# A feed-forward down projection as seven block products instead of eight, in a one-core Trainium2 kernel

## The chip, the cores and the metric

The kernel runs on one core of a Trainium2 chip. The metric is the device time of one execution in microseconds. The engines are named as the profile names them: PE is TensorE (matmuls; PEld are its weight loads), DVE is VectorE, ACT is ScalarE, POOL is GpSimd, SP is SyncE, which here only issues DMAs. A semaphore orders work between engines.

## The reference

Two transformer blocks over 1024 tokens of width 1024, in float32. The first block runs twice and mixes a gated linear attention (GLA) with a differential attention; the second mixes latent attention, a short convolution and a state-space branch, and ends in the feed-forward part that the change is about:

```python
for l in range(DEPTH):                       # DEPTH = 2, first block
    h = rms_norm(x, norm_g[l]) * (1.0 + scale[:, None]) + shift[:, None]
    proj = h @ w_in[l]
    gq, gk, gv, glr, gz, dq, dk, dv, dz = split_columns(proj)
    ...                                      # GLA branch, differential branch (dq, dk, dv, dz)
    x = x + gate[:, None] * (concat(o_gla, o_diff) @ w_out[l])
...                                          # second block: mixers, then
h = rms_norm_2(x, norm_ffn_pre)
u = causal_dwconv(h @ ffn_w_up, ffn_conv_w) + ffn_conv_b     # 1024 x 5632, width 3
gate, up = split(u, 2)                                       # 2816 features each
x = x + rms_norm_2((silu(gate) * up) @ ffn_w_down, norm_ffn_post)   # 2816 -> 1024
```

Below, "features" are the 2816 rows of silu(gate) * up, stored with features on partitions: 22 chunks of 128 features by 1024 tokens.

## The kernel before

**Matmuls in three parts.** Every float32 operand x is split into a high part (rounded, made by an ACT copy) and a low part (x minus high, a subtraction made by POOL or DVE), and each product is hi·hi + hi·lo + lo·hi: three matmuls of 128 x 128 by 128 x 512.

**Stages.** Two layers of GLA, differential projection, attention and output projection; the second block's mixers; then `stage_ffn`: three plain up chunks, 19 iterations of the up projection by seven block products (a Strassen-Winograd scheme, table `WINOGRAD`; weights in four sums s1 to s4, normalised activations in four sums t1 to t4), and the down projection.

**Differential projection** (`stage_diff_project`, once in each layer, through the generic `stage_project`). Its jobs are half-depth weight tiles of 128 x 2048: z first half, z second half, q first half, q second half, k first half; k's second half is loaded and split by `keys_and_norm`. SP loads tile t into the one staging buffer `difp_raw` (L704) when the low part of tile t−1 has been made; ACT makes the high part (L756), POOL the low part (L787, 4.6 us). ACT's program order matters: the high part of k's first half stands ahead of the eight evictions of q (square L1566, copy L1567), and after these come the high parts of k's second half (L1699), whose low parts POOL makes in two pieces (L1625). PE's `keys` waits for the first of these pieces within its first token tile. DVE has only the reductions L1578 here.

**Up loop.** In iteration s, DVE's program order is: the add q2 (L4498, PSUM plus SBUF), the feature product of the chunk before (L4478), the four weight sums of the next iteration (L4490 to L4495), the adds e and c22 (L4498), the add c21, a three-tap convolution in PSUM (L4462, L4464, L4467), the add c12, a three-tap convolution in `ffn_sg`. PE's product 3 of each iteration waits for that iteration's q2, and q2 stands behind the whole row of the iteration before in DVE's queue. POOL makes the low parts of the seven weight operands of the next iteration (`low`, L4139). At the loop's end it also makes the low parts of the first features for the down projection (L4144). A chunk of features goes to DRAM (`hid`, 512 KB) when it is made.

**Down projection.** Tokens by 1024 outputs, in two passes over the 22 feature chunks (first all tokens' first 512, then the others), each step 4 token tiles x 2 output halves x 3 matmuls: 44 x 24 = 1056 matmuls (L4231). A step needs 128 x 512 features (256 KB, split by ACT and POOL) and, where the weight isn't kept, 128 x 1024 weights (512 KB, split by ACT and POOL or DVE).

The lines of the up loop that the change enters, on DVE:

```python
add(u_half(1, 1), u_half(1, 0), s, 1, s_e)
dve.wait_ge(s_e, s + 1)
add(u_half(1, 1), u_half(1, 1), s, 2, s_c22)
dve.wait_ge(s_prod, NPROD * s + 6)
add(u_half(1, 0), u_half(1, 0), s, 1, s_c21)
```

Of the kernel before, what the change touches and what calls it, by code (L numbers as in the profile page):

```python
# [23 lines left out]
P = 128  # L24
S = 1024
# [1518 lines left out]
def stage_diff_project(nc, m, jobs, qk, ssq, z, mix, base, block, start):  # L1544
# [9 lines left out]
    def setup(ctx, q):  # L1554
        q.sq = ctx.enter_context(m.tensor("difp_sq", [P, 2, DIFF_W], F32))

# [18 lines left out]
    def dve_unit(dve, q, g, job, u, psum):  # L1575
# [6 lines left out]
                  act_before=act_after_first, block=block,  # L1582
# [2278 lines left out]

def ffn_up_job(w_up, j):
    return Job(("up", j), [wtile(w_up, P * j, P), wtile(w_up, FFN + P * j, P)], KC, 2 * P, "F",
               spread=(j == 0))
# [51 lines left out]

class DownOperands:


    FIRST, LAST, SLOTS, HIDS, STAGED, POOLED = 3, 6, 14, 12, 4, 6  # L3920

    def __init__(self, up, w_down, hid):
        self.up, self.w_down, self.hid = up, w_down, hid
        self.loads = NSTEP - self.SLOTS

    def chunk(self, k):

        return k if k < NF else NSTEP - 1 - k

    def loaded(self, n):  # L3930

        return n if n < NF else self.loads - 1 - n

    def weight(self, c):

        return [t[:, 2 * (c % 2):2 * (c % 2) + 2, :] for t in self.up.tokens(WINOGRAD[c % self.SLOTS // 2][1])]

    def hidden(self, k):

        k %= self.HIDS  # L3940
        return [t[:, k, :] for t in self.up.tokens("b12")] if k < 4 else self.up.slot(ALLPROD - 8 + k - 4)

    def staged_w(self, n):
        b = n % self.STAGED
        return self.up.raw[:, b // 2, D * (b % 2):D * (b % 2) + D].rearrange("p (h n) -> p h n", h=2)

    def staged_h(self, k):
        return self.up.sums[:, NWINO % 2, k % self.STAGED, :]

    def steps(self):  # L3950

        f, l = self.FIRST, self.LAST
        for a in (0, NF):
            yield list(range(a, a + f)), (2, 0, 1, 3) if a == 0 else (0, 1, 2, 3), False
            for k in range(a + f, a + NF - l):
                yield [k], (0, 1, 2, 3), False
            yield list(range(a + NF - l, a + NF)), (0, 1, 2, 3), True


def stage_ffn(nc, m, w_up, w_down, hid, fcols, w_post, out, xres, block, opening):  # L3960
# [6 lines left out]
    with ExitStack() as ctx:  # L3967
        (s_ev, s_std, s_prod, s_hi, s_lo, s_plo, s_first, s_tsum, s_thi, s_tlo, s_sum, s_pad, s_tap, s_conv, s_silu, s_f, s_st,
         s_q1, s_c11, s_q2, s_e, s_c22, s_c21, s_c12) = semaphores(
            nc, ctx, m, "ffn", "ev std prod hi lo plo first tsum thi tlo sum pad tap conv silu f st q1 c11 q2 e c22 c21 c12")  # L3970
        s_raw = semaphores(nc, ctx, m, "ffn", "raw0 raw1")
        s_hraw, s_wraw = (semaphores(nc, ctx, m, "down", " ".join(f"{n}{b}" for b in range(DownOperands.STAGED)))
                          for n in ("hraw", "wraw"))
        s_x, s_out = (semaphores(nc, ctx, m, "postf", " ".join(f"{n}{b}" for b in range(3))) for n in ("x", "out"))
        (s_hhi, s_hlo, s_whi, s_wlo, s_wlov, s_step, s_fin, s_sq, s_act, s_r, s_t, s_new, s_w) = semaphores(
            nc, ctx, m, "down", "hhi hlo whi wlo wlov step fin sq act r t new w")
# [5 lines left out]
        raw, sums = sb("raw", [P, 2, KC * WCOLS]), sb("sums", [P, 2, 4, 512])  # L3982
        t_hi, t_lo = sb("t_hi", [P, 4, 4, 512], F32R), sb("t_lo", [P, 4, 4, 512], F32R)
        f, sg, u = sb("f", [P, S]), sb("sg", [P, S]), sb("u", [P, 2, pad + S])
# [3 lines left out]
        down = DownOperands(op, w_down, hid)  # L3988
        halves = [slice(0, 512), slice(512, 1024)]
        t_post, junk = [sums[:, (NWINO - 1) % 2, 2 * b:2 * b + 2, :].rearrange("p a n -> p (a n)") for b in range(2)]  # L3990
        rows = [u[:, 0, 0:D], u[:, 1, 0:D], f[:, :]]

        def tap(j, k, up):
            c = 2 * NF * k + NF * up + j
            return fcols[:, c:c + 1]
# [36 lines left out]
        def _(sp):  # L4032
# [12 lines left out]
            def store(j):  # L4045
                sp.wait_ge(s_f, j + 1)
                sp.dma_start(hid[P * j:P * j + P, :], f[:, :]).then_inc(s_st, 16)

            def load_hidden(k):
                if k >= down.STAGED:  # L4050
                    sp.wait_ge(s_hlo, k - down.STAGED + 1)
                else:
                    sp.wait_ge(s_lo, NPROD * (NWINO - 1))
                c, half = down.chunk(k), k // NF
                sp.wait_ge(s_st, 16 * (c + 1 if half == 0 else NF))
                sp.dma_start(down.staged_h(k), hid[P * c:P * c + P, halves[half]]).then_inc(s_hraw[k % down.STAGED], 16)

            def load_weight(n):
                if n >= down.STAGED:
                    last = n - down.STAGED  # L4060
                    if last < down.POOLED:
                        sp.wait_ge(s_wlo, last + 1)
                    else:
                        sp.wait_ge(s_wlov, last - down.POOLED + 1)
                else:
                    done = NWINO - 2 + n // 2
                    sp.wait_ge(s_lo, NPROD * done + 6)
                    sp.wait_ge(s_sum, 4 * (done + 1))
                c = down.loaded(n)
                sp.dma_start(down.staged_w(n).rearrange("p h n -> p (h n)"),  # L4070
                             w_down[P * c:P * c + P, :]).then_inc(s_wraw[n % down.STAGED], 16)

            def load_row(i):
                if i >= 3:
                    sp.wait_ge(s_out[i % 3], 16 * (i // 3))
                sp.dma_start(rows[i % 3], xres[P * i:P * i + P, :]).then_inc(s_x[i % 3], 16)

            def store_row(i):
                sp.wait_ge(s_new, i + 1)
                sp.dma_start(out[P * i:P * i + P, :], rows[i % 3]).then_inc(s_out[i % 3], 16)  # L4080
# [9 lines left out]
            for j in range(PLAIN, NF - 1):  # L4090
                store(j - 1)
                if j + 3 < NF:
                    load(j + 3)
            for n in range(2):
                load_weight(n)
            for k in range(4):
                load_hidden(k)
            for n in range(2, 4):
                load_weight(n)
            store(NF - 2)  # L4100
            for k in range(4, 8):
                load_hidden(k)
                load_weight(k)
            store(NF - 1)
            sp.dma_start(sg[:, :], w_post).then_inc(s_w, 16)
            load_row(0)
            load_row(1)
            for k in range(8, NSTEP):
                load_hidden(k)
                if k < NF:  # L4110
                    load_weight(k)
                if k == 12:
                    sp.wait_ge(s_st, 16 * NF)
                    load_row(2)
                if k == 31:
                    for i in range(3):
                        store_row(i)
                        load_row(i + 3)
                    store_row(3)
                    load_row(6)  # L4120
                if k >= 35 and k - 35 + NF < down.loads:
                    load_weight(k - 35 + NF)
            store_row(4)
            load_row(7)
            for i in range(5, NT - 1):
                store_row(i)
            i = NT - 1
            for half in range(2):
                sp.wait_ge(s_new, NT + half)
                sp.dma_start(out[P * i:P * i + P, halves[half]], rows[i % 3][:, halves[half]]).then_inc(s_out[i % 3], 16)  # L4130
            for b in range(3):
                sp.wait_ge(s_out[b], 16 * (len(range(b, NT, 3)) + (b == i % 3)))

        @block.gpsimd
        def _(pool):
# [5 lines left out]
            def hidden_low(k):  # L4141
                pool.wait_ge(s_hhi, k + 1)
                hi, lo = down.hidden(k)
                pool.tensor_tensor(lo, down.staged_h(k), hi.bitcast(F32), ALU.subtract).then_inc(s_hlo, 1)  # L4144

            def weight_low(n):
                pool.wait_ge(s_whi, n + 1)
                hi, lo = down.weight(down.loaded(n))
                pool.tensor_tensor(lo, down.staged_w(n), hi.bitcast(F32), ALU.subtract).then_inc(s_wlo, 1)
# [3 lines left out]
            for k in range(4):  # L4153
                hidden_low(k)
            for n in range(down.POOLED):
                weight_low(n)
            for k in range(4, NSTEP):
                hidden_low(k)

        @block.tensor  # L4160
        def _(pe):
# [57 lines left out]
            def bank_free(i):  # L4219
                if i == 3:  # L4220
                    pe.wait_ge(s_f, NF)
                    return
# [12 lines left out]
            def ready(k):  # L4235
                pe.wait_ge(s_hlo, k + 1)
                n = k if k < NF else k - down.SLOTS
                if n < NF and k >= NF:
                    return
# [525 lines left out]
```

## Time and profile before

| | us |
|---|---|
| three runs | 2383.88, 2387.17, 2389.91 |
| median | 2387.17 |
| the profiled execution | 2386.57 |
| its span | 2384.8 |
| PE busy | 2317.7 (97%) |
| DVE, ACT, POOL busy | 1259.8 (53%), 1063.5 (45%), 601.8 (25%) |
| up loop: first product to last | 1777.1 to 2139.6 |
| down projection: first matmul to last | 2140.02 to 2379.39 |

The profile is one execution. All times in it are counted from the start of the span. "Busy" is the share of the span in which an engine works. A chain of waits is the work that ended last, followed backwards; a timeline lists instructions in order with the idle time before them and what ended it. A matmul's recorded duration (0.389 us) is longer than the distance to the next one (0.2267 us), since they are pipelined: what a run of matmuls costs is read from their starts.

### The profile page before, as it was taken

What the parts mean: (1) busy time and instruction counts of PE and PEld (TensorE: products, weight loads), DVE (VectorE), ACT (ScalarE), POOL (GpSimd) and SP (SyncE); (2) the same over time, 40 slices, a digit from 0 to 9 for tenths busy, and PEclk for the clock granted to TensorE, in tenths of its full rate; (3) what the DMA queues carried; (4) which work ended last, traced back from release to release, by engine and by line L of the source; (5) the groups of instructions that cost most, each with busy time, mean ns of one, the idle gap of its engine ahead of it and who ended that gap; (6) DMA issues with size and microseconds to landing.
All of it is one profiled execution on the core that took longest, in us unless ns stands there. A gap on an engine that the chain in (4) does not pass through costs nothing. (4 is left out here: it accounts for less than half of the span.)

```text
span 2384.8 us, 33134 instructions
## 1 busy us (share of the span) xinstructions
PE 2317.7 (97%) x12824; PEld 1890.1 (79%) x12824; DVE 1259.8 (53%) x1772; ACT 1063.5 (45%) x2262; POOL 601.8 (25%) x415
## 2 busy tenths in 40 slices
PE   7999999899999999999999999999999999999999
PEld 4887787778887787778888887677888888888887
DVE  5955205875544502795550466550787777774121
ACT  5444333773535323684434454553653333334221
POOL 2200110332310021132421130112214444465130
PEclk9999999999999999999999999999999999999999
DMA  7432110113212120103211100003222222237231
GB/s 255 150 125 71 36 53 1 37 49 128 71 47 88 36 71 18 36 1 124 89 53 30 58 1 10 19 10 140 98 81 80 80 80 88 90 133 250 86 132 45
DMA packets 139073, 181.87 MB, mean 76 GB/s; under 512 B 8700, under 2 KB 102307, under 8 KB 138917
## 3 DMA queue, kind: packets, MB, share of 16 engines
q1 hardware_dynamic: 137877, 179.74, 22.2%
q8 instruction: 103, 1.69, 0.3%
q14 instruction: 53, 0.43, 0.1%
q10 hardware_dynamic: 1040, 0.00, 0.0%
HBM read 151.41 MB, written 28.31 MB: 75 GB/s over the span
## 5 line engine op out<-in xcount | busy, mean ns | idle before, releaser
L856 PE MATMUL ps<-w_hi,hT_hi 128*128 128x512 f32 (+1 forms) x384 | 142.2, 370 | 2.1 <-PEq L4649 1.0
L856 PE MATMUL ps<-w_lo,hT_hi 128*128 128x512 f32 (+1 forms) x384 | 142.1, 370 | 0.0
L856 PE MATMUL ps<-w_hi,hT_lo 128*128 128x512 f32 (+1 forms) x384 | 142.1, 370 | 0.0
L856 PE MATMUL ps<-hT_hi,w_hi 128*128 128x512 f32 x360 | 140.5, 390 | 0.0
L4139 POOL TENSOR_TENSOR w_lo<-ffn_sums,w_hi 128x512 fp32r<-128x512 f32 x76 | 96.8, 1298 | 171.8 <-ACT w_hi L4321 171.8
L856 PE MATMUL ps<-hT_lo,w_hi 128*128 128x512 f32 x360 | 140.1, 389 | 0.0
L787 POOL TENSOR_TENSOR w_lo<-difp_raw,w_hi 128x2048 fp32r<-128x2048 f32 x8 | 36.8, 4604 | 386.0 <-ACT w_hi L756 386.0
L856 PE MATMUL ps<-hT_hi,w_lo 128*128 128x512 f32 x328 | 127.7, 389 | 0.0
L4189 PE MATMUL ps<-ffn_t_hi,w_hi 128*128 128x512 f32 x304 | 118.4, 389 | 0.7 <-DVE ffn_u L4498 0.7
L4189 PE MATMUL ps<-ffn_t_hi,w_lo 128*128 128x512 f32 x304 | 118.3, 389 | 0.0
L4189 PE MATMUL ps<-ffn_t_lo,w_hi 128*128 128x512 f32 x304 | 118.3, 389 | 0.0
L2235 PE MATMUL ps<-w_hi,hT_hi 128*128 128x512 f32 x288 | 114.1, 396 | 1.0 <-PEq L4660 0.6
L2235 PE MATMUL ps<-w_hi,hT_lo 128*128 128x512 f32 x288 | 112.3, 390 | 0.0
L2235 PE MATMUL ps<-w_lo,hT_hi 128*128 128x512 f32 x288 | 112.1, 389 | 0.0
L1225 PE MATMUL ps<-w_hi,hT_hi 128*128 128x512 f32 x256 | 106.5, 416 | 1.2 <-PEq L4649 1.2
L4498 DVE TENSOR_TENSOR ffn_u<-ffn_u,ps 128x512 f32<-128x512 f32 x95 | 65.0, 685 | 80.4 <-PE ps L4189 77.4
L932 DVE SCALAR_TENSOR_TENSOR glap_cv<-glap_u,cols,glap_cv 128x1024 f32<-128x1024 f32 x48 | 78.7, 1639 | 42.5 <-ACT glap_cv L909 41.4
L1225 PE MATMUL ps<-w_hi,hT_lo 128*128 128x512 f32 x256 | 100.1, 391 | 0.0
L1225 PE MATMUL ps<-w_lo,hT_hi 128*128 128x512 f32 x256 | 99.4, 390 | 0.0
L1578 DVE TENSOR_REDUCE qk_ssq<-difp_sq 128x8 f32<-128x512 f32 x16 | 11.0, 686 | 167.1 <-ACT difp_sq L1566 167.1
L1941 ACT ACTIVATE big<-ps,att_nb 128x640 f32<-128x640 f32 (+7 forms) x128 | 94.4, 748 | 7.6 <-DVE att_nb L1928 7.2
L1928 DVE TENSOR_REDUCE att_nb<-ps 128x1 f32<-128x640 f32 (+7 forms) x88 | 86.4, 1022 | 16.5 <-PE ps L1918 16.5
(576 smaller groups left out, 6483.6 us busy)
## 6 DMA issues: line engine op xcount, KB each, us to landing
ffn_raw<-in_ffn_w_up SPq DMA_DIRECT2D x40, 512.0 KB, 4.6
mix_gla<-in_w_ada SPq DMA_DIRECT2D x32, 512.0 KB, 3.5
ffn_raw<-in_ffn_w_down SPq DMA_DIRECT2D x30, 512.0 KB, 4.7
xres<-big SPq DMA_DIRECT2D x24, 512.0 KB, 2.6
hid<-ffn_f SPq DMA_DIRECT2D x22, 512.0 KB, 2.6
ffn_sums<-hid SPq DMA_DIRECT2D x44, 256.0 KB, 3.8
glap_raw<-in_w_in SPq DMA_DIRECT2D x10, 1024.0 KB, 5.4
difp_raw<-in_w_in SPq DMA_DIRECT2D x10, 1024.0 KB, 5.0
```

What stands on the lines that cost most here:

```text
L787: pool.tensor_tensor(m.w_lo[:, b, 0:w], raw[:, 0:w], m.w_hi[:, b, 0:w].bitcast(F32), ALU.subtract).then_inc(s_lo, 1)
L856: mm = nc.tensor.matmul(out, l, r, start=(job.part != 1 and c == 0 and k == 0), stop=(job.evac and c == job.chunks - 1 and k == len(pairs) ...
L932: ins = nc.vector.scalar_tensor_tensor(out=cv, in0=u[:, j:j + S], scalar=self.tap_col(n, j), in1=cv, op0=ALU.mult, op1=ALU.add)
L1225: mm = nc.tensor.matmul(out, (m.hT_lo if k == 2 else m.hT_hi)[:, lc, toks], (lo if k == 1 else hi)[:, c, :], start=(opens and (c, k) == or ...
L1578: nc.vector.tensor_reduce(ssq[:, i, 0:G], groups(q.sq[:, i % 2, :]), AX_X, ALU.add).then_inc(q.extra["sum"], 1)
L1928: self.nc.vector.tensor_reduce(self.nb[:, n % 4, mp, 0:nh], self.s_of(n, mp), AX_X, ALU.max, negate=True).then_inc(self.s_neg, 1)
L1941: ins = self.nc.scalar.activation(self.p_of(n, mp)[:, k, :], self.s_of(n, mp)[:, k, :], ACT.Exp, bias=self.nb[:, b, mp, k:k + 1], accum_ou ...
L2235: mm = nc.tensor.matmul(out, l, r, start=(first and c == 0 and n == 0), stop=(last and c == KC // 2 - 1 and n == 2))
L4139: pool.tensor_tensor(lo, op.source(n), hi.bitcast(F32), ALU.subtract).then_inc(s_lo, 1)
L4189: mm = nc.tensor.matmul(ps[:, bank(s, acc), :], l[:, c, :], r_[:, c, :], start=(first and c == 0 and i == 0), stop=(c == 3 and i == 2), sk ...
L4498: nc.vector.tensor_tensor(dst, left, ps[:, bank(s, k), :], ALU.add).then_inc(signal, 1)
```

## The change

**Down projection.** The 22 chunks are paired (chunk j goes to row `j//2 + 11*(j%2)`), so that features and weights form 2 x 2 blocks: two halves of the features' chunks by two token halves (left operand), two halves of the feature chunks by two output halves (right operand). Seven block products (table `DOWN`) of 11 steps take the place of eight: 77 steps x 4 token tiles x 3 = 924 matmuls. Each step loads a left and a right operand of 128 x 512 (256 KB each). Results are combined on DVE and moved out of PSUM by ACT between products; the closing normalisation is rearranged.

**Feature sums.** Four of the left operands are sums of feature blocks. DVE makes them in the up loop, four `tensor_tensor` of 128 x 512 with both inputs in SBUF for each pair of chunks, in every odd iteration between the adds c22 and c21, the first pair at s = 0; SP stores them to DRAM (1 MB a pair). POOL's low parts of the up loop do not wait for them. The features' buffer is doubled.

**Weight sums.** Four of the right operands are sums of blocks of `ffn_w_down`. They do not depend on data and are made in the two differential projections: class `PartSums`, in "moves" of two 512 KB loads, four chained DVE subtractions of 128 x 512 and one 1 MB store, through one buffer. Layer 0 has six moves, layer 1 five. SP issues two moves after each of the first three weight loads, and within a move SP waits for the store before, and for the sums.

**The first low parts** of the down projection (features and weights) now start behind the last iteration's work on ACT; POOL no longer makes four feature low parts within the last iteration.

```diff
+class PartSums:
+    def move(self, sp, n):
+        k = self.ks[n]
+        if n:
+            sp.wait_ge(self.s_store, 16 * n)
+        for i in range(2):
+            c = k + FFN // P // 2 * i
+            sp.dma_start(self.buf[:, 2 * i:2 * i + 2, :],
+                         self.w_down[P * c:P * c + P, :].rearrange("p (h n) -> p h n", h=2)).then_inc(self.s_load, 16)
+        sp.wait_ge(self.s_sum, 4 * (n + 1))
+        sp.dma_start(self.wsum[P * k:P * k + P, :].rearrange("p (s n) -> p s n", n=512),
+                     self.buf[:, :, :]).then_inc(self.s_store, 16)
...
+    def sums(self, dve, n):
+        b11, b12, b21, b22 = (self.buf[:, i, :] for i in range(4))
+        dve.wait_ge(self.s_load, 32 * (n + 1))
+        dve.tensor_tensor(b11, b12, b11, ALU.subtract).then_inc(self.s_sum, 1)
+        dve.wait_ge(self.s_sum, 4 * n + 1)
+        dve.tensor_tensor(b12, b22, b12, ALU.subtract).then_inc(self.s_sum, 1)
...
+    def sp_job(sp, q, t):
+        for n in range(2 * t - 2, 2 * t):
+            if 0 <= n < len(parts.ks):
+                parts.move(sp, n)
+
+    def dve_before(dve, q):
+        for n in range(len(parts.ks)):
+            parts.sums(dve, n)
...
+DOWN = (("a11", "b11", 0, True), ("s2", "t2", 1, True), ("a12", "b21", 0, False), ("s3", "t3", 1, False),
+        ("s1", "t1", 0, True), ("a22", "t4", 1, False), ("s4", "b22", 0, False))
+NK = NF // 2
+NDOWN = NPROD * NK
...
+            for n in range(NK, NDOWN):
+                load_left(n)
+                load_right(n)
...
             for n in range(ALLPROD):
                 low(n)
-            for k in range(4):
-                hidden_low(k)
             for n in range(down.POOLED):
-                weight_low(n)
-            for k in range(4, NSTEP):
-                hidden_low(k)
+                left_low(n)
+                right_low(n)
+            for n in range(down.POOLED, NDOWN):
+                left_low(n)
...
+            for n in range(NDOWN - down.LAST):
+                ready(n)
+                for i in range(4):
+                    if n % NK == 0:
+                        bank_free(n // NK, i)
+                    mm = step(n, i)
+                mm.then_inc(s_step, 1)
...
             for s in range(NWINO):
-                if s == NWINO - 1:
-                    for k in range(4):
-                        hidden_high(k)
                 q1(s)
...
+            def feature_sums(q):
+                a11, a21, a12, a22 = (f[:, c, h] for c in range(2) for h in halves)
+                s1, s2, s3, s4 = (down.feature_sums(q)[:, k, :] for k in range(4))
+                dve.wait_ge(s_f, 2 * q + 2)
+                if q:
+                    dve.wait_ge(s_fst, 16 * q)
+                nc.vector.tensor_tensor(s1, a21, a22, ALU.add).then_inc(s_fsum, 1)
+                nc.vector.tensor_tensor(s3, a11, a21, ALU.subtract).then_inc(s_fsum, 1)
...
                 add(u_half(0, 1), u_half(1, 0), s, 1, s_q2)
+                if s == 0:
+                    feature_sums(0)
                 feature(j - 1)
...
                 add(u_half(1, 1), u_half(1, 1), s, 2, s_c22)
+                if s % 2:
+                    feature_sums((s + 1) // 2)
                 dve.wait_ge(s_prod, NPROD * s + 6)
                 add(u_half(1, 0), u_half(1, 0), s, 1, s_c21)
...
             feature(NF - 1)
-            for n in range(down.POOLED, NF):
-                weight_low(n)
+            feature_sums(NK - 1)
+            for n in range(down.POOLED, NDOWN):
+                right_low(n)
+                if n == 2 * NK - 1 + down.AHEAD:
+                    dve.wait_ge(s_y21, 4)
+                    combine(1, y12, y21, s_y12)
...
+            for i in range(4):
+                dve.wait_ge(s_fin, i + 1)
+                nc.vector.tensor_tensor(y12[:, i, :], y12[:, i, :], ps[:, down.BANKS[0][i], :], ALU.add).then_inc(s_y12, 1)
+                dve.wait_ge(s_y12, 4 + i + 1)
+                weigh(down.scaled(4 + i), y12[:, i, :], 1)
+                finish(4 + i, (y11[:, i, :], down.scaled(4 + i)), 12 + i + 1)
```

What SP issues in the differential projection of layer 0, before (-) and now (+). `difp_raw` is the staging buffer of the projection's weight tiles, `parts` the buffer of the moves, `wsum` their place in DRAM; the four loads that stood in a row are those of z's second half, q's two halves and k's first half:

```order
-L704 DMA difp_raw<-in_w_in 128x4x512 x4
-L1615 UNCONDITIONAL_BRANCH
-L704 DMA difp_raw<-in_w_in 128x4x512
...
+L704 DMA difp_raw<-in_w_in 128x4x512
+L1561 DMA parts<-in_ffn_w_down 128x1024 x2
+L1564 DMA wsum<-parts 128x2048
+L1561 DMA parts<-in_ffn_w_down 128x1024 x2
+L1564 DMA wsum<-parts 128x2048
+L704 DMA difp_raw<-in_w_in 128x4x512
```

The pair of moves stands three times between the tile loads of layer 0 (in layer 1 the third time only one move), and the load of k's first half comes behind the last of them.

What DVE runs in an odd iteration of the up loop, now: the four weight sums (L4612 to L4617, before L4490 to L4495), the adds e and c22 (L4620, before L4498), the four feature sums into `hT_raw`, then the add c21 and the convolution in PSUM:

```order
L4612 TENSOR_TENSOR ffn_sums<-ffn_raw 128x512
L4613 TENSOR_TENSOR ffn_sums<-ffn_raw 128x512
L4615 TENSOR_TENSOR ffn_sums<-ffn_sums,ffn_raw 128x512
L4617 TENSOR_TENSOR ffn_sums<-ffn_raw,ffn_sums 128x512
L4620 TENSOR_TENSOR ffn_u<-ffn_u,ps 128x512 x2
L4628 TENSOR_TENSOR hT_raw<-ffn_f 128x512
L4629 TENSOR_TENSOR hT_raw<-ffn_f 128x512
L4631 TENSOR_TENSOR hT_raw<-hT_raw,ffn_f 128x512
L4633 TENSOR_TENSOR hT_raw<-ffn_f,hT_raw 128x512
L4620 TENSOR_TENSOR ffn_u<-ffn_u,ps 128x512
L4582 TENSOR_SCALAR ps<-ffn_u,fcols 128x1024
```

and before, in every iteration:

```order
L4493 TENSOR_TENSOR ffn_sums<-ffn_sums,ffn_raw 128x512
L4495 TENSOR_TENSOR ffn_sums<-ffn_raw,ffn_sums 128x512
L4498 TENSOR_TENSOR ffn_u<-ffn_u,ps 128x512 x3
L4462 TENSOR_SCALAR ps<-ffn_u,fcols 128x1024
L4464 SCALAR_TENSOR_TENSOR ps<-ffn_u,fcols,ps 128x1024
```

The three adds e, c22 and c21 stood together; the four sums now stand between the second and the third of them.

## Rows read from the trace of the kernel before

**Rows 1.** The page's head: span, busy time, and the DMA rate in 40 slices.

```profile
span 2384.8 us, 33134 instructions
PE 2317.7 (97%) x12824; PEld 1890.1 (79%) x12824; DVE 1259.8 (53%) x1772; ACT 1063.5 (45%) x2262; POOL 601.8 (25%) x415
GB/s 255 150 125 71 36 53 1 37 49 128 71 47 88 36 71 18 36 1 124 89 53 30 58 1 10 19 10 140 98 81 80 80 80 88 90 133 250 86 132 45
```

**Rows 2.** The chain that ended last, its end: start us, us, what.

```profile
2140.02 239.37 PE ps L4231 x1056
```

**Rows 3.** DVE timeline, up iteration 13: start, us, what, [idle before <-releaser].

```profile
2033.32 0.68 DVE L4490 TENSOR_TENSOR ffn_sums<-ffn_raw 128x512 f32<-128x512 f32 x1
...
2035.85 1.40 DVE L4498 TENSOR_TENSOR ffn_u<-ffn_u,ps 128x512 f32<-128x512 f32 x2
2041.15 0.69 DVE L4498 TENSOR_TENSOR ffn_u<-ffn_u,ps 128x512 f32<-128x512 f32 x1 [3.90 <-PE ps L4189]
...
2050.08 0.69 DVE L4498 TENSOR_TENSOR ffn_u<-ffn_u,ps 128x512 f32<-128x512 f32 x1
```

**Rows 4.** PE timeline, up iteration 18, product 3.

```profile
2128.83 0.50 PE L4189 MATMUL ps<-ffn_t_hi,w_hi 128*128 128x512 f32 x1 [0.68 <-DVE ffn_u L4498]
```

**Rows 5.** POOL timeline, up iteration 13.

```profile
2036.74 3.81 POOL L4139 TENSOR_TENSOR w_lo<-ffn_sums,w_hi 128x512 fp32r<-128x512 f32 x3 [9.91 <-ACT w_hi L4321]
2040.49 2.56 POOL L4139 TENSOR_TENSOR w_lo<-ffn_raw,w_hi 128x512 fp32r<-128x512 f32 x2
2042.98 1.32 POOL L4139 TENSOR_TENSOR w_lo<-ffn_sums,w_hi 128x512 fp32r<-128x512 f32 x1
```

**Rows 6.** DVE timelines at 52, 1247 and 2124 us, both inputs in SBUF.

```profile
52.47 2.27 DVE L614 TENSOR_TENSOR w_lo<-open_wraw,w_hi 128x512 fp32r<-128x512 f32 x2
...
1247.07 8.15 DVE L932 SCALAR_TENSOR_TENSOR mixp_cv<-mixp_u,bcols,mixp_cv 128x1024 f32<-128x1024 f32 x3 [6.95 <-ACT mixp_cv L909]
...
2123.53 2.19 DVE L4464 SCALAR_TENSOR_TENSOR ffn_sg<-ffn_u,fcols,ffn_sg 128x1024 f32<-128x1024 f32 x1
```

**Rows 7.** POOL timelines at the same places.

```profile
52.30 1.29 POOL L364 TENSOR_TENSOR hT_lo<-open_f,hT_hi 128x512 fp32r<-128x512 f32 x1 [1.43 <-DVE hT_hi L607]
...
1248.89 5.25 POOL L787 TENSOR_TENSOR w_lo<-mixp_raw,w_hi 128x2048 fp32r<-128x2048 f32 x1 [16.50 <-ACT w_hi L756]
...
2120.39 6.47 POOL L4144 TENSOR_TENSOR hT_lo<-ffn_sums,hT_hi 128x512 fp32r<-128x512 f32 x4
```

**Rows 8.** DMA issues: what, queue, count, KB each, median us to landing.

```profile
ffn_raw<-in_ffn_w_down SPq DMA_DIRECT2D x30, 512.0 KB, 4.7
xres<-big SPq DMA_DIRECT2D x24, 512.0 KB, 2.6
...
difp_raw<-in_w_in SPq DMA_DIRECT2D x10, 1024.0 KB, 5.0
```

**Rows 9.** POOL timeline, differential projection of layer 0.

```profile
275.83 4.60 POOL L787 TENSOR_TENSOR w_lo<-difp_raw,w_hi 128x2048 fp32r<-128x2048 f32 x1 [160.75 <-ACT w_hi L756]
...
357.81 2.36 POOL L1625 TENSOR_TENSOR qkn_wlo<-difp_raw,qkn_whi 128x1024 fp32r<-128x1024 f32 x1 [17.14 <-ACT qkn_whi L1699]
```

**Rows 10.** ACT timeline, the same stage.

```profile
334.00 1.92 ACT L756 ACTIVATE w_hi<-difp_raw 128x2048 fp32r<-128x2048 f32 x1 [19.42 <-PE ps L856]
...
337.94 0.60 ACT L1566 ACTIVATE difp_sq<-ps 128x512 f32<-128x512 f32 x1
...
356.67 1.06 ACT L1699 ACTIVATE qkn_whi<-difp_raw 128x1024 fp32r<-128x1024 f32 x1
```

**Rows 11.** PE timelines, the keys of layer 0 and of layer 1.

```profile
360.22 0.50 PE L1645 MATMUL ps<-qkn_whi,hT_hi 128*128 128x512 f32 x1 [1.84 <-POOL qkn_wlo L1625]
...
927.79 0.50 PE L1645 MATMUL ps<-qkn_whi,hT_hi 128*128 128x512 f32 x1 [1.84 <-POOL qkn_wlo L1625]
```

**Rows 12.** Stretches: us, busy time and count of PE, PEld, DVE, ACT, POOL, granted clock, DMA.

```profile
362.00:367.00 5.00, 4.81 (x16) 3.66 (x16) 0.69 (x1) 1.06 (x3) 0.49 (x1) 0.74 0.00 0
...
930.00:935.00 5.00, 4.87 (x21) 4.05 (x22) 1.93 (x3) 1.12 (x3) 0.07 (x1) 1.00 0.00 0
```

More of the change, by code:

```diff
@@ L3926, in chunk @@
[L3926 to L3960, printed above, removed]
+    SUMS = ("s1", "s2", "s3", "s4")
@@ L4113, in _ @@
                     sp.wait_ge(s_st, 16 * NF)
+                    sp.wait_ge(s_fst, 16 * NK)
                     load_row(2)
[L4115 to L4126, printed above, removed]
@@ L4127, in _ @@
-            i = NT - 1
+            for x in range(3, len(rows)):
+                load_row(x)
+            store_row(0)
+            load_row(len(rows))
+            for x in range(1, NT - 1):
+                store_row(x)
+            x = NT - 1
             for half in range(2):
[L4129 to L4132, printed above, removed]
+                sp.wait_ge(s_new, 2 * x + half + 1)
+                sp.dma_start(out[P * tiles[x]:P * tiles[x] + P, halves[half]],
+                             rows[x % len(rows)][:, halves[half]]).then_inc(s_out, 16)
@@ L4217, in winograd, with ready @@
                 product(NPROD * s + 6)
[L4219 to L4222, printed above, removed]
-                for b in (2 * i, 2 * i + 1):
-                    last = NWINO - 1 if (NWINO - 1) % 2 == b // 3 else NWINO - 2
-                    pe.wait_ge((s_c11, s_c21, s_c12)[b % 3], last + 1)
-            def step(k, i, half):
-                (h_hi, h_lo), (w_hi, w_lo) = down.hidden(k), down.weight(down.chunk(k))
+            def ready(n):
+                pe.wait_ge(s_alo, n + 1)
+                if n < down.POOLED:
+                    pe.wait_ge(s_blo, n + 1)
+                else:
+                    pe.wait_ge(s_blov, n - down.POOLED + 1)
@@ L4229, in step @@
+            def step(n, i):
+                r, k = divmod(n, NK)
+                (a_hi, a_lo), (b_hi, b_lo) = down.unit(n, 0), down.unit(n, 1)
                 toks = slice(P * i, P * i + P)
-                for n, (l, r_) in enumerate(((h_hi, w_hi), (h_hi, w_lo), (h_lo, w_hi))):
-                    mm = nc.tensor.matmul(ps[:, 2 * i + half, :], l[:, toks], r_[:, half, :],
-                                          start=(k % NF == 0 and n == 0), stop=(k % NF == NF - 1 and n == 2))
-                return mm
@@ L4235, in ready @@
[L4235 to L4239, printed above, removed]
-                if n < down.POOLED:
-                    pe.wait_ge(s_wlo, n + 1)
-                else:
-                    pe.wait_ge(s_wlov, n - down.POOLED + 1)
+                for j, (l, r_) in enumerate(((a_hi, b_hi), (a_hi, b_lo), (a_lo, b_hi))):
+                    mm = nc.tensor.matmul(ps[:, down.BANKS[DOWN[r][2]][i], :], l[:, toks], r_,
+                                          start=(DOWN[r][3] and k == 0 and j == 0), stop=(k == NK - 1 and j == 2),
+                                          skip_group_check=True)
@@ new lines, in weigh, with finish @@
+            def weigh(dst, src, half):
+                nc.vector.tensor_tensor(dst, src, sg[:, halves[half]], ALU.mult).then_inc(s_t, 1)
+            def finish(x, parts, done):
+                i, row = tiles[x], rows[x % len(rows)]
+                dve.wait_ge(s_x[x], 16)
+                dve.wait_ge(s_t, done)
+                dve.wait_ge(s_r, x + 1)
+                for half in range(2):
+                    nc.vector.scalar_tensor_tensor(out=row[:, halves[half]], in0=parts[half], scalar=r[:, i:i + 1],
+                                                   in1=row[:, halves[half]], op0=ALU.mult, op1=ALU.add).then_inc(s_new, 1)
@@ L4720, in build @@
         m.ps = ctx.enter_context(nc.psum_tensor("ps", [P, NBANK, 512], F32))
+        with m.tensor("hT_raw", [P, 2, KC, S], F32) as m.hT_raw:
+            pass
         m.hT_hi, m.hT_lo = sb("hT_hi", [P, KC, S], F32R), sb("hT_lo", [P, KC, S], F32R)
```

444 lines of the change are left out of this document (278 added, 166 removed).

## Prediction

> **What bounds the kernel now.** I read the page's head first: PE works 97% of the span [rows 1], so a change counts only where it takes matmuls away or makes PE wait. The chain that ended last says where matmuls can go: its last long piece is the down projection, 1056 matmuls without a gap in 239.37 us [rows 2], which is 0.2267 us each. Everything else about this change is work for DVE, ACT, POOL and SP that today have room, 53%, 45% and 25% of the span [rows 1]; but room on average is not room where the work is put. So I then read, for the two places where work is added ahead of the down projection, who waits last: the timelines of DVE, POOL and PE in one iteration of the up loop [rows 3 to 5], and those of POOL, ACT and PE in the differential projection [rows 9 to 11].
>
> **The down projection.** 77 steps x 4 tiles x 3 = 924 matmuls for 1056: 132 x 0.2267 = **29.9 us less**, if each step's operands are there in 2.72 us (12 matmuls). A step needs two low parts of 128 x 512; POOL takes 1.29 for one [rows 7], so even in the first six steps, where it makes both, 2.6 is under 2.72, and later DVE makes one in 0.69. ACT makes two high parts, 0.6 each by an eviction of that size [rows 10]. Two loads of 256 KB a step are 524 KB in 2.72 us, 193 GB/s; one fortieth of the span has run at 250 [rows 1]. I take no stall within the products. At the end one more DVE add of 0.69 [rows 3] stands between the last matmul and the last store, partly beside the other work there: +0.5. At the seam PE could be late: ACT now begins the first operands behind the last iteration's work, and POOL and DVE make the first low parts while DVE also has the last pair's feature sums. Nothing in the trace shows this seam; 0 is the low bound (all ready while the last product runs), 3.5 the high one (four sums, each held by a POOL operation of 1.29, less the time PE has in hand); I take +1.3, nearer the low end since the operands have a last product's 2.7 us of cover.
>
> One gain comes along: in iteration 18 PE waits 0.68 for DVE [rows 4], since a convolution on `ffn_sg` took 2.19 beside POOL's feature low parts [rows 6, 7], and these low parts leave the loop: −0.7.
>
> **Feature sums in the up loop.** This is where I differ from the arithmetic of busy shares. After c22 DVE is idle 3.90 us until PE's product lets c21 run at 2041.15 [rows 3]. Four sums like the four weight sums, which take 2.5 us together (2033.32 to 2035.85 [rows 3]), would end at 2039.8 and cost nothing. But in this very gap POOL makes six low parts back to back, from 2036.74 to 2044.30 [rows 5], and both read two operands from SBUF. The trace shows what that does. Two DVE subtractions of 128 x 512, 0.69 each elsewhere, took 2.27 us together when the first met a POOL low part begun just before [rows 6, 7]: the first waited out POOL's 1.29. A DVE operation of 128 x 1024 that runs in about 1.3 was held so that three took 8.15 us beside one POOL operation of 128 x 2048 [rows 6, 7]: held for the whole of it, not slowed in proportion. And where both have a queue they alternate: four POOL low parts took 6.47 instead of 5.2, with two DVE operations of 2.19 and 2.20 among them [rows 6, 7]. So I let the four sums alternate with POOL: the first begins when POOL's first ends, 2038.0, and each next one waits a POOL operation: 2038.0 + 0.6 + 3 x (1.29 + 0.6) = 2044.3, against 2041.15 when c21 would run: about 3.0 late. The adds and the convolution behind c21 use PSUM and are not held. What waits for that: q2 of the next iteration stands behind it in DVE's queue and ended at 2050.77 [rows 3]. PE's product 3 wants it at about 2051.9 (2128.83 less the 0.68 stall [rows 4], less four iterations of 84 x 0.2267 = 19.04). The slack is 1.1 to 1.2, so PE waits 1.8 us. In the even iterations DVE has no sums and recovers. Nine odd iterations: 9 x 1.8 = **+16 us**; bounds 0 (no hold) and 9 x 2.4 = 22. The first pair's sums at s = 0 stand before a feature product and meet one or two low parts: +1 (0 to 2.9).
>
> The Trainium skill ("SBUF — State Buffer", section "Who interferes with whom") says that DVE and GpSimd share one pair of ports as an exclusive lock, and that a `tensor_tensor` with both inputs in SBUF contends with GpSimd's reads, the second to issue being fully blocked. The rows above agree, and go by the instruction. Were it a matter of busy shares alone, these sums would cost 0 and the total be 16 lower.
>
> **Weight sums in the differential projections.** A move is a chain, since SP waits in it: two 512 KB loads (4.7 to landing, the second issued about 0.4 later [rows 8], 5.2), four chained subtractions at 0.7 (2.85, each waiting for the one before), a 1 MB store before the buffer is free (512 KB stores land in 2.6, a 1 MB load in 5.0 [rows 8]; between them I take 3.9), and about 0.3 of signals: 12.3 us. The next weight tile's load stands behind two moves. Today each such load is issued as soon as POOL has made the last low part, some 10 us before it is needed. Walk layer 0 from its start at 268.3: move 0's sums meet POOL's 4.6 us low part of z at 275.83 [rows 9] and are held to 280.4; its store lands at 287.3. Move 1's store is issued at 295.6; q's first half loads behind it, sharing. Move 2's sums meet that tile's low part (held about 2.7); move 3's store is issued near 324, and q's second half, whose high part ACT made at 312.7 before, is there only at 330.2. Its low part ends at 336.8, 3 us after PE wants it. Moves 4 and 5 end at 352; k's first half loads then, and lands near 358.6. Its high part stands ahead of q's eight evictions in ACT's order (before, it ran at 334.00 and the evictions from 337.94 [rows 10]), so the table load and evictions (1.1 us each at ACT's own pace) run from 360.5 to 371, k's second half comes at 370 to 371, its high part takes 1.06 and its first low piece 2.36 [rows 9, 10]: ready at 374.5, where PE got it at 360.22 [rows 11]. Layer 0: **+14**. Layer 1 has one move fewer ahead of k: the load goes out near 340 of the same scale, and the end is 3 late: **+3**. Bounds: with 11.5 us a move, and neither holds nor shared bandwidth, 2 and 0; with every move at 15 (both loads and the store at 5.5 to 6) 30 and 14.
>
> **Clock.** In layer 0, after PE's wait of 1.84 us at the keys, the granted clock over the next stretch is 0.74 [rows 11, 12]; after the same wait in layer 1 it stays at 1.00 [rows 12]; in that stretch PE lost some 1.6 us. The change adds about nine waits of 1.8 and two or three longer ones. Half of twelve at 1.6 would be 10, and the 0.68 wait in the up loop [rows 4] was not followed by a fall; I take +6 (0 to 15).
>
> **Sum.** −29.9 − 0.7 + 0.5 + 1.3 + 16 + 1 + 17 + 6 = +11. On the profiled execution's 2386.57 that is 2397.8; the median of the runs is 0.6 higher, so **2398**.
>
> **Rivals.** *The sums fit* (the other side): DVE's sums slip in ahead of POOL's reads, or POOL's low parts come later than c22 by then. The decision point is 1.1 us: if c21 is no more than that late, that is, held by less than one POOL operation of 1.29, the up loop costs nothing. With the seventeen and half the clock term gone (−20) it is 2378; with short moves as well (diff terms 5 in place of 17) 2366. For it: in rows 3 the gap is longer than the sums. Against it: POOL's row starts 0.5 us before the gap and outlasts it [rows 5]. *Moves are short, the hold is real*: 11.5 us a move, without holds: +2 in place of +17, clock +3: 2380 to 2386, about no change. *Moves are long*: 15 us each: 44 in place of 17, 2425; against it, no 512 KB row has such a median [rows 8]. *Supply*: two loads a step need 193 GB/s for 209 us, and the trace shows 250 only for one slice of 60 us [rows 1]; if a step took 3.0 rather than 2.72, 77 x 0.28 = +22, 2420; the steps of before move at most 768 KB in 5.44 us, 145 GB/s, so it isn't shown to hold, but the engines that make the parts have room, and I give it little. *The change doesn't do what it says*: the count of matmuls is fixed by the loops; I see no way.
>
> **How the numbers follow.** Chances: forecast 0.45 (2390 to 2407); sums fit, with or without short moves, 0.22 (2362 to 2380); short moves alone 0.18 (2380 to 2390); long moves or supply 0.15 (2407 to 2430). The likeliest is 2398. For 8 in 10 I leave out the lower half of the sums-fit case and half of the slow ones: 2371 to 2416. This kernel's measurement tells 0.3%, 7 us, from no change: below 2380: 0.24; between: 0.23; above 2394: 0.53.
>
> **What would show it.** In the profile after: PE waits of about 1.8 us for DVE's `ffn_u` add before product 3 in iterations 2, 4, and so on, and the four sums at about 1.9 us each instead of 0.6; a PE wait near 334 and one of some 15 us near 360 in layer 0, a short one in layer 1; in the down projection 924 gapless matmuls over 209 us. No such waits for DVE in the up loop, or waits for POOL or DMA inside the down projection, would make the prediction wrong.

## The result and the profile after

The changed kernel takes 2395.97 us (median of six runs, 2394.53 to 2397.96) against 2387.64 for the kernel before: a ratio of 1.0039, interval 1.0029 to 1.0049. It is 0.4% slower, although it runs 132 matmuls less. The forecast was 2398.

The page's head after the change, where [rows 1] stood before:

```profile
span 2392.8 us, 33468 instructions
PE 2292.6 (96%) x12692; PEld 1865.8 (78%) x12692; DVE 1455.9 (61%) x1934; ACT 1099.9 (46%) x2350; POOL 659.8 (28%) x448
```

PE is busy 25 us less, and the span is 8 us longer: PE waits 33 us more. The list of who PE waited for (engine, line, waited for: us in total, times, longest) names the places:

```profile
PE ps L4298 <- DVE ffn_u L4620: 12.7, 10, 1.6
PE ps L856 <- POOL w_lo L787: 11.2, 2, 6.8
...
PE ps L1693 <- POOL w_lo L787: 6.0, 1, 6.0
PE ps L1961 <- ACT big L1989: 5.3, 12, 1.1
PE ps L1693 <- POOL qkn_wlo L1673: 5.1, 2, 3.3
```

The first is the up loop; the others are the two differential projections, but for L1961, an attention's wait that was there before. Before, the longest waits of the projections were the two of 1.84 in [rows 11]. By stage, read as the distance between the same matmuls in the two traces:

| stage | before | after | change |
|---|---|---|---|
| differential projection, layer 0 | 115.8 | 135.2 | +19.4 |
| attention, layer 0 | 125.1 | 123.0 | −2.1 |
| differential projection, layer 1 | 116.0 | 122.1 | +6.1 |
| attention, layer 1 | 128.1 | 129.3 | +1.2 |
| latent attention and what lies beside it | 159.6 | 156.6 | −3.0 |
| up loop | 362.8 | 377.4 | +14.7 |
| down projection | 239.1 | 209.7 | −29.4 |
| last matmul to end | 5.9 | 6.4 | +0.5 |
| all others | | | +0.6 |
| sum | | | +8.0 |

Layer 0's projection before (first line) and after, and the down projection after (us, then busy time and count of PE, PEld, DVE, ACT, POOL, granted clock, DMA share, GB/s):

```profile
268.30:384.10 115.80, 113.74 (x506) 93.33 (x506) 14.20 (x22) 35.68 (x50) 23.10 (x6) 0.99 0.15 46
...
268.80:404.00 135.20, 119.06 (x504) 96.87 (x504) 42.83 (x46) 34.48 (x50) 22.90 (x6) 0.94 0.37 133
...
2176.70:2386.40 209.70, 209.47 (x925) 173.16 (x923) 144.36 (x130) 105.61 (x202) 117.48 (x75) 1.00 0.65 218
```

The down projection holds 218 GB/s over 210 us with PE at work all the time but one wait of 0.4 us. Nearly all of the cost is ahead of it, where its operands are made.

### The profile page after: what moved, and what is told of

Same layout as the page of the kernel before. It is cut to its first block and busy times, and to the rows that moved or that the text cites. A ratio compares the mean times of both kernels' runs of the same rounds, so it can differ in the third digit from the quotient of the medians.

```text
span 2392.8 us, 33468 instructions
## 1 busy us (share of the span) xinstructions
PE 2292.6 (96%) x12692; PEld 1865.8 (78%) x12692; DVE 1455.9 (61%) x1934; ACT 1099.9 (46%) x2350; POOL 659.8 (28%) x448
## 5 line engine op out<-in xcount | busy, mean ns | idle before, releaser
L4247 POOL TENSOR_TENSOR w_lo<-ffn_sums,w_hi 128x512 fp32r<-128x512 f32 x76 | 104.8, 1399 | 177.7 <-ACT w_hi L4427 177.7
L4247 POOL TENSOR_TENSOR w_lo<-ffn_raw,w_hi 128x512 fp32r<-128x512 f32 x57 | 82.3, 1456 | 53.3 <-ACT w_hi L4427 53.3
L1573 DVE TENSOR_TENSOR parts<-parts 128x512 f32<-128x512 f32 x11 | 31.7, 2884 | 104.1 <-DMA parts<-in_ffn_w_down 104.1
```

The costliest lines, as they stand in the source:

```text
L1573: dve.tensor_tensor(b11, b12, b11, ALU.subtract).then_inc(self.s_sum, 1)
L4247: pool.tensor_tensor(lo, op.source(n), hi.bitcast(F32), ALU.subtract).then_inc(s_lo, 1)
```

## The experiments

### The up loop: POOL's low parts wait for the sums

First the changed kernel itself. DVE in up iteration 13 (start, us, operation, idle before), the same iteration as in [rows 3], where c21 followed the adds e and c22:

```profile
2068.94 1.40 DVE L4620 TENSOR_TENSOR ffn_u<-ffn_u,ps 128x512 f32<-128x512 f32 x2
2070.26 1.41 DVE L4628 TENSOR_TENSOR hT_raw<-ffn_f 128x512 f32<-128x512 f32 x1
2071.60 1.78 DVE L4629 TENSOR_TENSOR hT_raw<-ffn_f 128x512 f32<-128x512 f32 x1
2073.30 1.78 DVE L4631 TENSOR_TENSOR hT_raw<-hT_raw,ffn_f 128x512 f32<-128x512 f32 x1
2075.12 1.67 DVE L4633 TENSOR_TENSOR hT_raw<-ffn_f,hT_raw 128x512 f32<-128x512 f32 x1
2076.71 0.68 DVE L4620 TENSOR_TENSOR ffn_u<-ffn_u,ps 128x512 f32<-128x512 f32 x1
```

POOL's low parts beside them, the first three and one more:

```profile
2069.83 4.70 POOL L4247 TENSOR_TENSOR w_lo<-ffn_sums,w_hi 128x512 fp32r<-128x512 f32 x3 [9.37 <-ACT w_hi L4427]
2074.49 1.75 POOL L4247 TENSOR_TENSOR w_lo<-ffn_raw,w_hi 128x512 fp32r<-128x512 f32 x1
```

and PE, product 3 of the iteration behind it:

```profile
2086.37 0.50 PE L4298 MATMUL ps<-ffn_t_hi,w_hi 128*128 128x512 f32 x1 [1.29 <-DVE ffn_u L4620]
```

The sums take 1.4 to 1.8 each instead of 0.68; c21 comes 7.77 after the first of the adds e and c22, where it came 5.30 after it before, so 2.5 late; PE then waits. The matmul starts show 1.45 lost at each of the nine places (1.75 at the first) and 1.02 at s = 0. Behind each of these ten waits one more distance between matmuls is 0.34 instead of 0.23; with that they come to 15.5 us, and less the 0.95 of the stall in iteration 18, which is gone, that is all but 0.2 of the stage's +14.7. The edit makes POOL's first low part of a weight sum wait for the four feature sums:

```diff
             for n in range(ALLPROD):
+                s = n // NPROD - 1
+                if n % NPROD == 1 and s > 0 and s % 2:
+                    pool.wait_ge(s_fsum, 4 * ((s + 1) // 2 + 1))
                 low(n)
```

> The changed kernel, but in each odd iteration of the up loop POOL's first low part of a sum waits until DVE has made the four feature sums. Theory (the sums are held by POOL's low parts): the sums take 2.5 us together, the nine PE waits of about 1.45 us go, the up loop falls from 377 to about 364 us, the total from 2396 to about 2383. Rival (four more operations are simply too much for DVE's row): up loop and total stay. Second rival (the late low parts then hold the convolution on ffn_sg): half of the waits stay, total 2388 to 2392.

Measured: 2389.25 us (2386.80 to 2396.97 in eleven runs), ratio to the kernel before 1.0012, interval 1.0003 to 1.0020; the up loop 368.9 us, 8.5 less. (The total fell by 6.7 only: in the profiled execution layer 0's projection, which the edit leaves alone, took 1.8 more.) That is the second rival's outcome. The DVE rows of the same iteration:

```profile
2066.93 0.69 DVE L4631 TENSOR_TENSOR hT_raw<-ffn_f 128x512 f32<-128x512 f32 x1
2067.53 0.68 DVE L4632 TENSOR_TENSOR hT_raw<-ffn_f 128x512 f32<-128x512 f32 x1
2068.13 0.69 DVE L4634 TENSOR_TENSOR hT_raw<-hT_raw,ffn_f 128x512 f32<-128x512 f32 x1
2068.85 0.69 DVE L4636 TENSOR_TENSOR hT_raw<-ffn_f,hT_raw 128x512 f32<-128x512 f32 x1
2070.89 0.69 DVE L4623 TENSOR_TENSOR ffn_u<-ffn_u,ps 128x512 f32<-128x512 f32 x1 [1.35 <-PE ps L4301]
...
2076.30 1.43 DVE L4585 TENSOR_SCALAR ffn_sg<-ffn_u,fcols 128x1024 f32<-128x1024 f32 x1
2077.76 2.19 DVE L4587 SCALAR_TENSOR_TENSOR ffn_sg<-ffn_u,fcols,ffn_sg 128x1024 f32<-128x1024 f32 x1
```

The sums run at 0.69 and c21 waits for PE again, so four more operations are not too much for DVE: the first rival is out, and the hold by POOL is what made them long. But POOL's row now ends later and meets the convolution on `ffn_sg`, 1.43 for 0.75 and 2.19 for 1.29:

```profile
2075.88 1.29 POOL L4247 TENSOR_TENSOR w_lo<-ffn_sums,w_hi 128x512 fp32r<-128x512 f32 x1
2077.13 1.74 POOL L4247 TENSOR_TENSOR w_lo<-ffn_raw,w_hi 128x512 fp32r<-128x512 f32 x1
```

PE still loses 0.58 at seven of the nine places and 0.86 at the first; only the last is free.

### The differential projections: the moves in another place

SP in layer 0 of the changed kernel (start, us to issue; L1561 are a move's loads, L1564 its store, L704 the tile loads):

```profile
327.14 0.33 SPq L1564 DMA_DIRECT2D wsum<-parts  x1
327.51 0.43 SPq L704 DMA_DIRECT2D difp_raw<-in_w_in  x1
331.95 0.80 SPq L1561 DMA_DIRECT2D parts<-in_ffn_w_down  x2
343.81 0.33 SPq L1564 DMA_DIRECT2D wsum<-parts  x1
347.61 0.81 SPq L1561 DMA_DIRECT2D parts<-in_ffn_w_down  x2
355.45 0.33 SPq L1564 DMA_DIRECT2D wsum<-parts  x1
359.94 12.05 SPq L704 DMA_DIRECT2D difp_raw<-in_w_in  x2
```

k's first half is loaded at 359.94; before, that load went out at 319.35. In every second move DVE's first subtraction is held by POOL's low part of a weight tile, 4.5 to 4.6 us (one such row of POOL is shown last):

```profile
277.40 4.79 DVE L1573 TENSOR_TENSOR parts<-parts 128x512 f32<-128x512 f32 x1 [8.92 <-DMA parts<-in_ffn_w_down]
282.22 0.69 DVE L1575 TENSOR_TENSOR parts<-parts 128x512 f32<-128x512 f32 x1
...
307.36 4.75 DVE L1573 TENSOR_TENSOR parts<-parts 128x512 f32<-128x512 f32 x1 [9.89 <-DMA parts<-in_ffn_w_down]
...
337.00 4.60 DVE L1573 TENSOR_TENSOR parts<-parts 128x512 f32<-128x512 f32 x1 [9.89 <-DMA parts<-in_ffn_w_down]
...
336.56 4.50 POOL L787 TENSOR_TENSOR w_lo<-difp_raw,w_hi 128x2048 fp32r<-128x2048 f32 x1 [25.01 <-ACT w_hi L756]
```

And PE's waits that come of the late loads: at q's second half, at the keys (for the low part of k's first half), and within the keys (for the first low piece of k's second half):

```profile
341.20 0.77 PE L856 MATMUL ps<-w_hi,hT_hi 128*128 128x512 f32 x1 [6.81 <-POOL w_lo L787]
...
371.73 0.76 PE L1693 MATMUL ps<-w_hi,hT_hi 128*128 128x512 f32 x1 [6.01 <-POOL w_lo L787]
372.30 0.63 PE L1693 MATMUL ps<-w_lo,hT_hi 128*128 128x512 f32 x1
...
380.49 0.70 PE L1693 MATMUL ps<-qkn_whi,hT_hi 128*128 128x512 f32 x1 [3.29 <-POOL qkn_wlo L1673]
```

The edit leaves every move, but puts one behind the first tile's load, one behind the second, two behind the third, one behind the fourth, and layer 0's sixth behind the last (its sums behind q's reductions):

```diff
-        for n in range(2 * t - 2, 2 * t):
-            if 0 <= n < len(parts.ks):
-                parts.move(sp, n)
+        for n in {1: (0,), 2: (1,), 3: (2, 3), 4: (4,)}.get(t, ()):
+            parts.move(sp, n)
...
         load_tile(sp, q.raw, job, q.s_raw)
+        for n in range(5, len(moves.ks)):
+            moves.move(sp, n)
```

> The changed kernel, with the same moves of weight sums in another place of SP's queue: one after the first weight tile's load, one after the second, two after the third, one after the fourth, and in layer 0 the sixth behind the last tile's load, its sums behind the reductions of q. Traffic and sums are the same. Theory (the tile loads wait in SP's queue behind two moves each): layer 0's projection falls from 135 to 116 to 119 us, layer 1's from 123 to 116 to 118, and with what the attentions gave back the total is 2371 to 2378. Rival (the moves' traffic, or DVE and POOL holding each other, is the cost): it stays above 2388.

Measured: 2373.95 us (2371.67 to 2375.44), ratio 0.9947, interval 0.9934 to 0.9959. Layer 0's projection takes 118.0 us, 2.2 more than before the change, and layer 1's 116.0, as before, with the same moves in them:

```profile
268.70:386.70 118.00, 115.06 (x504) 94.28 (x504) 45.87 (x46) 35.67 (x50) 24.02 (x6) 0.97 0.41 152
838.00:954.00 116.00, 113.49 (x526) 93.60 (x528) 40.87 (x43) 36.23 (x53) 23.30 (x6) 1.00 0.37 136
```

The stage moves 152 and 136 GB/s, 46 before the change, and with DVE's sums in it that costs nothing in layer 1 and 2 us in layer 0. Those 2 us come and go with the clock: here matmuls are 0.43 apart from 364.3 to 368.6, behind the wait at the keys; with the same moves layer 0 takes 115.6 us in e3_both and e6_pause_at_seam, which have no such stretch, and 118.1 in e5_both_and_a11, which has one. What cost 25 us was the tile loads' place in SP's queue.

The other experiment on this stage takes the four subtractions out of the moves:

```diff
-        sp.wait_ge(self.s_sum, 4 * (n + 1))
+        sp.wait_ge(self.s_load, 32 * (n + 1))
...
     def sums(self, dve, n):
-        b11, b12, b21, b22 = (self.buf[:, i, :] for i in range(4))
...
+        pass
```

> The changed kernel in which the moves leave the four subtractions out (what is stored is the weights themselves, so the right operands of four products are not sums); loads, stores and SP's order are as in the change. Theory (a move is one chain: loads, sums with their hold, store): a move falls from 14 us to about 9.3, the load of k's first half goes out at about 330 instead of 360, layer 0's projection takes 116 to 120 us, layer 1's 116, total about 2374. Rival (DMA traffic): stays near 2396.

Measured: 2372.37 us (2372.06 to 2373.99), ratio 0.9942, interval 0.9928 to 0.9955; layer 0's projection 115.8 us, layer 1's 116.0. SP in layer 0:

```profile
318.70 1.41 SPq L1561 DMA_DIRECT2D parts<-in_ffn_w_down  x2
324.27 0.33 SPq L1564 DMA_DIRECT2D wsum<-parts  x1
328.07 13.52 SPq L704 DMA_DIRECT2D difp_raw<-in_w_in  x2
```

A move takes 9.8 us here, (328.07 − 269.24) / 6. With 17 us of sums (six times 2.85) and 12 us of holds out of the way, k's first half is loaded at 328.07 rather than 359.94. That is 8.7 us later than before the change, and still in time for PE, whose wait at the keys is the 1.84 of before. Both experiments agree against the rival, traffic. This one adds that the sums and their holds make up 29 of the 32 us by which the chain is shorter; it takes both out together, and their shares are read from the rows above.

### Both together, and what came late next

> Both edits, of e1_low_parts_wait and of e2_moves_spread. If the two losses are separate they add: 2396 less 13 less 20, about 2362, some 25 us under the kernel before. If one hides behind the other it is above 2370.

Measured: 2365.31 us (2363.50 to 2371.44), ratio 0.9922, interval 0.9908 to 0.9936. Against the sum of the two edits measured alone (2395.97 − 6.7 − 22.0 = 2367) it is 2 us faster, within the spread of its runs: the losses are separate, neither hides behind the other. The 2362 was missed by what the first edit left.

The next edit holds that remainder's cause away: the low part that met the convolution waits for it.

```diff
+                s = n // NPROD - 2
+                if n % NPROD == 0 and s > 0 and s % 2:
+                    pool.wait_ge(s_conv, conv_done(s + PLAIN, 0))
                 low(n)
```

> As e3_both, and POOL's low part of the next-but-one iteration's first operand waits, after odd iterations, until the convolution on ffn_sg is done. In e1_low_parts_wait that low part and the one ahead of it held this convolution (1.43 for 0.75 and 2.19 for 1.29), and PE still waited 0.58 in eight iterations. Theory (held by whole instructions): the hold of 0.9 goes, the other of 0.68 is within the 1.1 us that PE has in hand, so the 0.58 waits go: up loop 369 to about 364 us, total 5 lower than e3_both, about 2360. Rival (the low part now comes too late for its product, or holds the weight sums): the up loop stays at 369 or is longer.

Measured: 2364.39 us (2359.86 to 2367.19), ratio 0.9901, interval 0.9884 to 0.9917. The up loop fell to 363.0 us, with only the 1.02 at s = 0 left, as the theory said. The total did not follow: the median is 0.9 under e3_both's where 5 were expected. In the profiled execution, the slowest of the four, the down projection took 214.7 us for 209.5 in e3_both. PE waited once, and the rows of DVE and POOL say why:

```profile
2164.46 0.47 PE L4374 MATMUL ps<-ffn_t_hi 128*128 128x512 f32 x1 [3.66 <-DVE ffn_t_lo L4649]
```

```profile
2147.20 8.71 DVE L4593 TENSOR_SCALAR ffn_sg<-ffn_u,fcols 128x1024 f32<-128x1024 f32 x1
2155.95 1.28 DVE L4595 SCALAR_TENSOR_TENSOR ffn_sg<-ffn_u,fcols,ffn_sg 128x1024 f32<-128x1024 f32 x1
...
2151.58 3.77 POOL L4259 TENSOR_TENSOR ffn_t_lo<-ffn_sums,ffn_t_hi 128x512 fp32r<-128x512 f32 x3
```

One operation of 0.75 was kept out for 8 us, until POOL's last of seventeen low parts in an unbroken row had ended at 2155.35. The last convolution, the last features, their sums and the first low parts of DVE all stood behind it. After that wait the matmuls ran at 0.43 apart for some 3 us, the clock at half. Whether the other three executions had this wait too is not shown. The last edit gives POOL's row a pause there:

```diff
             for n in range(down.POOLED):
                 left_low(n)
+                if n == down.POOLED - 1:
+                    pool.wait_ge(s_conv, conv_done(NF - 1, 0))
                 right_low(n)
```

> As e5_both_and_a11, and POOL pauses once at the seam: before the sixth low part of a weight it waits until the last convolution on ffn_sg is done. In e5_both_and_a11 PE waited 3.83 in the down projection, since one DVE tensor_scalar on ffn_sg took 8.71 us beside POOL's unbroken row of low parts. Theory (that row kept the operation out): it takes 0.75 plus at most one low part, PE's wait in the down projection falls under 1 us, total about 2359 to 2360. Rival (the last feature's chain is late by itself, or the pause makes a low part late for PE): a wait of 2 us or more stays in the first seven steps, total 2363 or more.

Measured: **2359.86 us** (2358.31 to 2361.23), ratio to the kernel before 0.9893, interval 0.9876 to 0.9909: the lowest median of these kernels, 26 us under the 2386.03 of the kernel before beside it. Its interval overlaps e5_both_and_a11's, so the gain over that one shows in the profile rather than in the total. The operation takes 1.19, and the wait in the down projection is 1.06, just over the 1 us that was expected:

```profile
2142.52 1.19 DVE L4595 TENSOR_SCALAR ffn_sg<-ffn_u,fcols 128x1024 f32<-128x1024 f32 x1
...
2152.23 1.28 DVE L4613 SCALAR_TENSOR_TENSOR ffn_f<-ps,fcols,ffn_sg 128x1024 f32<-128x1024 f32 x1 [5.88 <-ACT ffn_sg L4425]
```

What is left there is another order: the last features now wait 5.88 for ACT, whose silu stands behind high parts that wait for loads into buffers that POOL's paused row frees.

## Why the prediction was right, point by point

- **Down projection**, −29.9: the stage fell by 29.4 with a wait of 0.39 in it. That wait is the seam's +1.3; the two loads a step were supplied.
- **End of the up loop**, −0.7: PE's stall in iteration 18 is gone (0.84 by matmul starts). POOL's row beside the last convolution is not gone, it only starts later; in the changed kernel the seam had room for it, in e5_both_and_a11 not.
- **Last add**, +0.5: 0.55.
- **Feature sums**, +16 and +1: 9 x 1.45 (one of 1.75) and 1.02, so +13.4 and +1.0, or 15.5 together with the slower distance behind each wait. Mechanism and place were as put, and e1_low_parts_wait shows the hold as the cause. The size was off by the step of the alternation: I let each further sum begin a whole POOL operation and 0.6 after the one before, 1.89; the rows above have 1.34 for the first and 1.59 to 1.82 for the others. Added up that is 0.6 us less a place, and with the slack it is the 0.4 by which 1.8 was too much.
- **The Trainium skill**'s rule ("SBUF — State Buffer", section "Who interferes with whom"), an exclusive lock by the instruction and not a slowing: by that rule the up loop had to pay, by busy shares not. The trace agrees, with 4.79 for 0.69 beside a POOL operation of 4.61, and 0.69 when POOL waits.
- **Weight sums**, +14 and +3: +19.4 and +6.1. The walk's order of events was right (q's second half late, then the keys), its sizes were not: it put PE's wait for q's second half at 3, and it was 6.8; and in place of one wait of some 15 near 360 there were two, 6.0 and 3.3. Two terms of the walk were wrong. The second and third hold were 4.1 and 3.9 us, where I put 2.7; and I left out a wait: behind the last move SP waits for its store too, so k's load went out at 359.94 and not right behind the store at 355.45. The walk has that load at about 352.4 (it lands at 358.6, after the 6.2 us that q's second half is given from 324 to 330.2). It went out 7.5 us later: 4.1 for that wait, 2.6 for the holds, the rest spread over the moves.
- **Clock**, +6: this is the term that failed. In the up loop the nine waits were not followed by slow matmuls, but for the one distance of 0.34, and the stretch's granted clock is 1.00. In layer 0's projection it is 0.94 against 0.99, with matmuls 0.43 apart behind each of the three long waits, yet that added next to nothing. What ends the last of these waits is a chain without PE in it:

```profile
365.03 1.91 ACT L756 ACTIVATE w_hi<-difp_raw 128x2048 fp32r<-128x2048 f32 x1 [28.61 <-DMA difp_raw<-in_w_in]
367.08 4.51 POOL L787 TENSOR_TENSOR w_lo<-difp_raw,w_hi 128x2048 fp32r<-128x2048 f32 x1 [26.02 <-ACT w_hi L756]
...
376.96 1.06 ACT L1747 ACTIVATE qkn_whi<-difp_raw 128x1024 fp32r<-128x1024 f32 x1 [0.76 <-DMA difp_raw<-in_w_in]
378.09 2.34 POOL L1673 TENSOR_TENSOR qkn_wlo<-difp_raw,qkn_whi 128x1024 fp32r<-128x1024 f32 x1 [6.50 <-ACT qkn_whi L1747]
```

  The second load of k goes out when POOL's 4.51 is done (371.62), and PE got the piece at 380.49, 19.8 later from the stage's start than before (360.22). That is the stage's whole +19.4; by these rows slow matmuls ahead of 380.49 only made the wait shorter, which no run tested. In layer 1 they did cost: 1.5 of its 6.1, by matmuls 0.43 apart behind a wait of 4.35. Three stages that the change does not touch moved by −2.1, +1.2 and −3.0 while their granted clock went from 0.97 to 1.00, from 1.00 to 0.99 and from 0.96 to 0.98; in the first, matmuls near 421 us ran at half clock before and none did after. So the weight sums came to 24.0 where 17 were forecast, and the clock to −2.4 (1.5 less 3.9) where +6 was; together 21.6 for 23.
- **Rivals.** "The sums fit" fell: its decision point was c21 being 1.1 late, and it was 2.5 late. "Moves are short" fell with k's load at 359.94. A move did take 15.1 on average, (359.94 − 269.22) / 6, as in "moves are long", yet by holds and by sharing with the tile loads, not by slow transfers, and only up to k's load: 25 us, not 44. The supply rival fell, 218 GB/s for 210 us.

The total was 2 us from the forecast, and in part that was luck: the weight sums cost 7.0 more than forecast and the clock 8.4 less, and nothing in the forecast tied these two misses together. The place of each loss but the clock's, and its mechanism, was forecast; its size only for the down projection and, to a tenth, for the feature sums.

What stays open is what moves the clock in the attentions. Their length goes with it and with no edit: layer 0's attention takes 123.0 us at a granted clock of 1.00 (after, e1_low_parts_wait), 124.1 to 124.4 at 0.99 (four traces) and 125.1 at 0.97 (before, e4_moves_without_sums). No run was made to tell why it differs from trace to trace.

## What to carry to other kernels

Before a DVE operation with two SBUF inputs is put into an idle gap, look at what POOL does in that gap, not at how long the gap is: four sums that fit by 1.3 us cost PE some 1.45 us in each of nine iterations, and a wait on POOL's side gave all of it back only when its row of work had another free place to go. A transfer that an in-order queue waits for (load, compute, store, through one buffer) delays everything issued behind it: put the loads with a due time ahead of it; the same 22 MB of moves cost 25 us in one order and 0 to 2 in another. And a saving at a kernel's end is not free when its operands are made earlier, beside a PE that is 97% busy.

## What the runs showed of the hardware that I had not expected

A DVE `tensor_scalar` with a single SBUF tensor as input is held by POOL's `tensor_tensor` as well. The first operation of the convolution on `ffn_sg` (128x1024) stands 152 times in the eight traces. 100 times no POOL operation was running when it began, and it took 0.75 or 0.76 us. 52 times one was running, and 51 of these took what was left of it and 0.55 more, 1.19 in e6_pause_at_seam and 1.43 in e1_low_parts_wait among them. The one left is the 8.71 of e5_both_and_a11, when POOL had low parts queued without a gap. In the same place of e3_both, with the same row of low parts, it took 1.21, and the `scalar_tensor_tensor` behind it alternated with POOL at 2.19. So a single operation can be kept out for the whole of a queue's row and not only for one operation of it; the rows do not show what decided which it was.
